# A hybrid decoder layer on eight cores: x, the residual, head 0's weights and y stored as one block per transfer

### Which function is being tuned?

```
h   = RMSNorm(x)
P   = h @ W_in                    # [q | k | v] and [u | g]
A   = DiffAttn(q, k, v)           # 4 heads, two softmax maps per head, ALiBi
R   = RG-LRU(conv4(u)) * gelu(g)
x   = x + concat(A, R) @ W_out
x   = x + relu(RMSNorm(x) @ W_up)^2 @ W_down
y   = RMSNorm(x)
```

### What was edited?

The host now writes four tensors in another order. `xf` becomes [8, 4, 128, 2, 512]: chunk, part, partition, the part's two row groups, 512 positions; so each of the 32 loads reads one contiguous block of 512 KB, and in it each partition's 4 KB are contiguous. `xo` becomes [4, 128, 8, 512] (one block of 2 MB per load, 16 KB per partition), head 0's weights get a tensor of their own, `wqk0` [2, 128, 4, 384] (768 KB per load, 6 KB per partition), and `yT` becomes [4, 4, 128, 2, 512] (512 KB per store). The on-chip side of every transfer is as it was: contiguous 4 KB (x) and 6 KB (weights) per partition, but pieces of 2 KB for `x1T`, where the residual and y lie.

```diff
-    xf = din("xf", [D, T])
-    xo = din("xo", [D, TO])
+    xf = din("xf", [8, 4, 128, 2, 512])
+    xo = din("xo", [4, 128, 8, 512])
+    wqk0 = din("wqk0", [2, 128, 4, 384])
...
-    yT = nc.dram_tensor("yT", [D, TO], F32, kind="ExternalOutput").ap()
+    yT = nc.dram_tensor("yT", [4, 4, 128, 2, 512], F32, kind="ExternalOutput").ap()
...
             e.dma_start(out=xst[s][:, 2 * q:2 * q + 2, :],
-                            in_=xf_v[:, 2 * q:2 * q + 2, c * 512:(c + 1) * 512]).then_inc(S_x[s][q], 16)
+                            in_=xf[c, q]).then_inc(S_x[s][q], 16)
...
-                e.dma_start(out=w0[:, 4 * half:4 * half + 4, :],
-                            in_=wqkv_v[0, :, 4 * half:4 * half + 4, :]).then_inc(S_w0[half], 16)
+                e.dma_start(out=w0[:, 4 * half:4 * half + 4, :], in_=wqk0[half]).then_inc(S_w0[half], 16)
...
-                e.dma_start(out=x1T[:, :, tsl], in_=xo_v[:, :, tsl]).then_inc(S_x1[tt], 16)
+                e.dma_start(out=x1T[:, :, tsl], in_=xo[tt]).then_inc(S_x1[tt], 16)
...
-                    e.dma_start(out=yT_v[:, 2 * q:2 * q + 2, tsl], in_=x1T[:, 2 * q:2 * q + 2, tsl]).then_inc(S_y, 16)
+                    e.dma_start(out=yT[tt, q], in_=x1T[:, 2 * q:2 * q + 2, tsl]).then_inc(S_y, 16)
```

More of the change, by code:

```diff
@@ L369, in build_program @@
     qaug = din("qaug", [NH, 4, 4, 2, 512], BF)
-    yT = nc.dram_tensor("yT", [D, TO], F32, kind="ExternalOutput").ap()
-    xf_v = xf.rearrange("(c p) t -> p c t", p=128)
-    xo_v = xo.rearrange("(c p) t -> p c t", p=128)
-    yT_v = yT.rearrange("(c p) t -> p c t", p=128)
+    yT = nc.dram_tensor("yT", [4, 4, 128, 2, 512], F32, kind="ExternalOutput").ap()
     wu_v = wu.rearrange("(c p) n -> p c n", p=128)
@@ L1512, in _prep_shared @@
         "wqkv": np.ascontiguousarray(wqkv),
+        "wqk0": np.ascontiguousarray(wqkv[0].reshape(2, 4, 128, 384).transpose(0, 2, 1, 3)),
         "wu": np.ascontiguousarray(w_in[:, 1536:2048]),
@@ L1559, in _in_maps @@
         m = dict(sh)
-        m.update({"xf": xs, "xo": np.ascontiguousarray(xT[:, own]), "pvec": p, "cbf": cbf, "kaug": kaug,
+        xs = np.ascontiguousarray(xs.reshape(4, 2, 128, 8, 512).transpose(3, 0, 2, 1, 4))
+        xo = np.ascontiguousarray(xT[:, own].reshape(8, 128, 4, 512).transpose(2, 1, 0, 3))
+        m.update({"xf": xs, "xo": xo, "pvec": p, "cbf": cbf, "kaug": kaug,
                   "qaug": qaug})
@@ L1576 @@
         b = core // 2
-        out[b, owns[core], :] = np.asarray(res.results[core]["yT"], np.float32).T
+        y = np.asarray(res.results[core]["yT"], np.float32)
+        out[b, owns[core], :] = y.transpose(0, 4, 1, 3, 2).reshape(TO, D)
     return out
```

### What did one profiled run look like?

How to read it: one execution, slowest core, us unless ns; L and a number is a source line. 1 busy time by engine, 2 the same in 40 slices (tenths; PEclk the granted TensorE clock), 3 DMA queues, 4 the chain that set the end, 5 groups by cost and what they waited for, 6 DMA issues and landing times.

```text
span 1146.9 us, 22975 instructions; the slowest of 8 cores (1141.3 to 1146.9 us)
## 1 busy us (share of the span) xinstructions
PE 1059.8 (92%) x7464; PEld 590.2 (51%) x7464; DVE 690.7 (60%) x1375; ACT 592.0 (52%) x766; POOL 156.5 (14%) x216
## 2 busy tenths in 40 slices
PE   4889979999998999989999989999999999999993
PEld 1456556656665656656664534444444444444441
DVE  2777668987888888788534445433344344333465
ACT  3678878778887788877763433201310231023232
POOL 2001050000200000200302015301310221030000
PEclk7989999999999999999999999999999999999998
DMA  8861130000100000100548006502420332040036
GB/s 242 265 176 51 44 103 3 2 23 1 37 2 3 23 2 2 37 3 2 149 124 269 4 28 187 142 12 76 146 74 1 109 111 74 1 120 1 1 98 196
DMA packets 45858, 84.49 MB, mean 74 GB/s; under 512 B 4016, under 2 KB 8496, under 8 KB 45744
## 3 DMA queue, kind: packets, MB, share of 16 engines
q1 hardware_dynamic: 45744, 83.01, 24.8%
HBM read 74.61 MB, written 8.39 MB: 72 GB/s over the span
## 4 chain that ended last, share of the span: by engine, by line
PE 68%; DVE 16%; issue 6%; DMA 4%; ACT 2%; POOL 1%; DVEq 1%; SPq 1%; ACTq 0%; POOLq 0%
PE PS L908 18%; PE P L966 18%; PE PS L715 6%; PE P L735 6%; PE P L853 4%; PE P L785 4%; PE P L798 3%; PE P L759 3%; DVE area_l L1274 3%; DVE area_l L1303 2%; PE P L772 2%; DVE hT L1398 2%; DMA attn_mixT<-wqkv 1%; PE P L818 1%; DVE area_l L1298 1%
## 5 line engine op out<-in xcount | busy, mean ns | idle before, releaser
L1126 ACT ACTIVATE QT<-PS 128x512 f32<-128x512 f32 x128 | 76.1, 597 | 303.2 <-PE PS L908 297.0
L983 ACT ACTIVATE pt<-PS 128x1024 bf16<-128x1024 f32 (+2 forms) x197 | 171.4, 893 | 55.2 <-PE P L735 20.7
L715 PE MATMUL PS<-QT,KT 68*128 68x512 bf16 (+3 forms) x640 | 166.9, 348 | 12.1 <-ACT pt L983 8.2
L1448 DVE TENSOR_TENSOR hT<-P,hT 128x512 f32<-128x512 f32 x128 | 87.9, 691 | 120.3 <-PE P L966 120.3
L966 PE MATMUL P<-attn_mixT,Vr 128*128 128x512 bf16 x512 | 131.4, 379 | 2.1 <-DVE hT L1448 2.1
L966 PE MATMUL P<-lru_mixT,area_w 128*128 128x512 bf16 x512 | 131.4, 379 | 0.0
L983 ACT ACTIVATE attn_mixT<-PS 128x1024 bf16<-128x1024 f32 (+3 forms) x123 | 108.6, 898 | 17.8 <-PE PS L715 9.5
L908 PE MATMUL PS<-area_l,area_w 128*128 128x512 bf16 x512 | 111.2, 379 | 0.0
L735 PE MATMUL P<-Vr,pt 128*128 128x129 bf16 x1336 | 104.4, 220 | 1.8 <-DVE att L1183 1.0
L735 PEld LDWEIGHTS P<-Vr,pt 128*128 128x128 bf16 x1336 | 87.0, 97 | 25.5 <-issue 3.3
L1391 DVE SCALAR_TENSOR_TENSOR lru_mixT<-PS,QT 128x512 bf16<-128x512 f32 x64 | 44.2, 691 | 66.3 <-ACT QT L1126 66.3
(11 more groups left out here) (120 smaller groups left out, 1549.6 us busy)
## 6 DMA issues: line engine op xcount, KB each, us to landing
wst<-wup SPq DMA_DIRECT2D x64, 256.0 KB, 3.4
wst<-wdn SPq DMA_DIRECT2D x64, 256.0 KB, 3.2
area_l<-xf SPq DMA_DIRECT2D x20, 512.0 KB, 11.9
hT<-xo SPq DMA_DIRECT2D x4, 2048.0 KB, 14.2
yT<-hT SPq DMA_DIRECT2D x16, 512.0 KB, 5.2
wst<-wqkv SPq DMA_DIRECT2D x24, 192.0 KB, 2.6
lru_mixT<-xf SPq DMA_DIRECT2D x8, 512.0 KB, 11.4
wst<-wout SPq DMA_DIRECT2D x16, 256.0 KB, 3.5
```

The source lines that it names most:

```text
L715: i = e.matmul(out[:, col0:512], lhsT=kT, rhs=QT[0:68, n % 2, m, col0:512], start=True, stop=not diag)
L983: e.activation(out=pt[place][:, :, col0:512], in_=PS[p % 2][:, :, col0:512], func=AF.Exp).then_inc(S["exp"], 1)
L1126: e.activation(out=sqm[ui % 2], in_=P[ui % 4][:], func=AF.Square).then_inc(S["upsq"], 1)
L1448: e.tensor_tensor(out=x1T[:, fc, tsl], in0=P[4 + di % 4][:], in1=x1T[:, fc, tsl], op=ALU.add).then_inc(S["x2add"], 1)
```

### What were the times without the change?

| | us |
|---|---|
| median of 3 runs (lowest, highest) | 1147.89 (1147.24, 1148.96) |
| the profiled execution, as timed | 1147.91 |
| its span on the slowest core (core 1) | 1146.9 |
| spans of the other cores | 1141.3 to 1146.7 |
| TensorE busy on core 1 | 1059.8 (92%) |

### Faster or slower?

Change in run time: -0.42%.

| | before | after |
|---|---|---|
| median of the runs, us | 1147.89 (5 runs, 1147.24 to 1149.20) | 1143.64 (5 runs, 1142.02 to 1145.24) |
| ratio, with its 95% interval | | 0.9958 [0.9944, 0.9972] |
| the profiled execution, as timed | 1147.91 | 1145.24 |
| its slowest core | 1146.9 (core 1) | 1144.2 (core 6) |
| mean of its eight spans | 1144.8 | 1139.8 |

The change gained 4.25 us, 0.4%. The profiled execution of the changed kernel is the slowest of its five, and in it one core stands out: core 6 at 1144.2, the next at 1141.0. So I compare means over the eight cores, and rows of core 1, which is also the core of the rows before.

A forecast was written before the change was run, and what follows sets the result against it. TensorE was busy 92% of 1146.9 us, so layout could act only at waits, chiefly the start with its full DMA engines. Start 2.8, chunk 6 0.6 and end 0 made 3.4 us off 1147.91: 1144.5 us, range 1139.5 to 1149.0.

The forecast's parts named there:

- What bounds the start: First 30 us: DMA engines full; head 0's second weight half lands last, then GpSimd's scaling, with hT of chunk 0 beside.
- The cap by the second path: Start: hT of chunk 0, complete 0.9 us ahead of GpSimd's end, limits TensorE's gain to 4.9 us.
- The start's term: Loads of x and head 0's weights: about 90 fewer packets per engine at 31 ns each save 2.8 us.
- The sign named for this: Start: a rate unchanged at 270 to 290 GB/s with half the packets would show the forecast wrong on packets.
- The argument against addresses: Later weight windows: with 2 KB packets, contiguous wu is no faster (121 ns) than wup at a 16 KB pitch (112 ns).
- The rule on pitches: Start: the skill's slowdown at large power-of-two row pitches would make the full 4.9 us due; wu and wup speak against it.
- the layout removes the stalls: Rival: start near 390 GB/s, 4.9 us; chunk 6 gives 1.5, clock up to 1.6; 1140 to 1141.5 us; chance 0.18.
- Chunk 6: Wait for chunk 6 of x behind the first attention unit: half the packets save 0.6 us, bounds 0 and 1.5.
- The end: Last stores: they keep their 2 KB packets; gain between 0 and 0.3 us, taken as 0.
- The residual: Residual's loads, covered by the last head's matmuls: no wait behind them in any view, costed at nothing.
- chunk 1 crowds out the weights: Rival at the start: chunk 1 queued whole by about 8 us, second weight half 3.7 us later, 1151 us; chance 0.12.
- bytes, not packets: Rival: engines wait for memory, 4 KB packets wait twice as long as 2 KB; gains 0 to 1 us, 1147.4; chance 0.30.

The follow-up runs named there:

- the repeat: The changed kernel run once more, unchanged, on one chip beside other kernels: median 1144.20 us, ratio 0.9959 to the kernel before.
- the move: Against the changed kernel, SyncE's loads of chunk 6 moved ahead of the third attention unit's constants: median 1139.09 us against 1144.20.

### Why was the prediction right, and where it was not?

The time, 1143.64, lies in the range and 0.9 us from the 1144.5 forecast, and "faster by over 0.2%" came true. The mechanism behind the largest term did not.

- **What bounds the start** was read rightly. The engines were full, the second weight half ended last, GpSimd's scaling behind it, and the path over hT of chunk 0 just beside; both moved by 3.5 us as means and TensorE followed. On core 1 hT now ends at 21.68 and GpSimd at 23.19. The cap by the second path never came into play.
- **The start's term, 2.8 us, is the step that failed.** It was 90 packets times 31 ns, "waiting goes with packets". Measured: 3.5 us, and none of x's part of it is due to packets. x with 2 KB packets in blocks wins as much as with 4 KB (13.0 and 12.9 us at the last square), and 4 KB packets at a pitch of 32 KB win nothing (16.4). The sign named for this, the rate unchanged at 270 to 290 GB/s with half the packets, could not show in the changed kernel, where packets and addresses change together; it shows in the kernel with the weights alone, 272 GB/s with 1239 packets in place of 1979. The cost was in the distance between rows: padding from 16 to 20 KB brings 2.4 us of the 3.0. Of the 3.5 at the scaling about 2.3 come from x (21.5 to 19.2) and 1.1 from the weights, whose new layout alone had brought nothing; for these 1.1 packets are not excluded. That the size came out near was luck: the middle value was taken for a mechanism that has no part in what x gained.
- **The argument against addresses was misread.** The prediction set wu, one block, beside wup, a 16 KB pitch, and found 121 and 112 ns for 2 KB. But those windows have shares of 63 and 28%, so the engines were idle for a good part of them, and they differ in tensor and size as well. x has its cost where all sixteen run at once, share 98% and more. A comparison at low load can't exclude a cost at full load. The trace of before had no pair of layouts at full load; x itself, in the earlier trace rows and in the 24 to 44 us window after, now gives one: 112 ns per 2 KB before, 20 x 16 x 0.999 / 6.95 x 2.048 = 94 after.
- **The rule on pitches.** The Trainium skill (DMA: Bandwidth & Descriptors, Latency and other measured facts) has copies slower at large power-of-two pitches, from 512 KB to 8 MB, and a pitch of 4 MB padded by 4 KB back at the full rate; it gives an aliasing of streams that move in step as the inferred cause. The runs agree in direction, and already at 16 KB: 272 to 299 GB/s with the same 4 KB of padding. No run here shows the cause. The prediction held that rule possible at 0.18, as "the layout removes the stalls"; its price of 4.9 us at the start and 390 GB/s was too high, since the blocks reach 316 GB/s. The Trainium skill's 3 cycles per packet (DMA: Bandwidth & Descriptors, Why small descriptors are slow (HBM only)) make, by an estimate, a difference of 2% between 2 and 4 KB; 312 and 315 GB/s fit that.
- **Chunk 6, 0.6 us.** From issue to first square 4.9 us became 4.4, TensorE's stall 4.4 became 3.9 (3.6 in the repeat): the size was about right. The reason stays open. Within one profile the stall runs from 3.4 to 5.5 us over the cores before and from 2.9 to 4.7 after, and as a mean it is 4.4 us with the padded rows and 4.2 with the blocks of 2 KB, where x comes early at the start, but 4.0 with 4 KB packets at the 32 KB pitch and 3.8 in the full change with 2 KB packets. The granted clock behind it gave 0.3 us at most: 4.1 us were won at the square, 4.4 at u.
- **The end, 0 us.** It was held at nothing because the stores keep their packets, and bounded at 0.3 because core 7 stood 0.3 us behind core 1. They do keep them, and yet the wait fell by 0.6 to 0.8 us on average and became even over the cores, 3.0 to 3.5 us in the profile. So the term was mis-sized, by the same wrong idea that packets are what counts. The bound of 0.3 also took the two cores of one execution for fixed, where another core is the slowest in the next. What of it reached the slowest core is not measured: y alone has a ratio whose interval runs from a gain of 2.3 us to none.
- **The residual**, costed at nothing, was read from too few cores. On core 1 no wait for it appears. On core 4 of the kernel before VectorE's first add onto it waits 2.4 us, and TensorE stands 0.44 us behind that add:

```profile
DVE hT L1335 <- DMA hT<-xo: 2.4, 1, 2.4
```

```profile
599.99 1.02 PE L853 MATMUL P<-attn_mixT,area_w 128*128 128x512 bf16 x4 [0.44 <-DVE hT L1335]
```

  In the changed kernel VectorE waits 1.3 to 1.4 us on cores 0, 3 and 5, and TensorE does not stand behind it. So the layout did not take this wait away, and zero was near only because TensorE hardly loses by it.
- **The rival "chunk 1 crowds out the weights"** had its sign: SP was done with chunk 1 at 8.1 us, "by 9". Its consequence did not come, the weights landed at 17.3 on core 1. So chunk 1 was queued early and did not delay the weights beyond what they gained.
- **The rival "bytes, not packets"** falls with a rate of 316 GB/s.
- **The slowest core.** The mean span of the profiled execution fell by 5.0 us and the median time by 4.25. The slowest of eight is drawn in part by the clock, as core 6 was, and so need not follow the mean. It is no rule that it gets less: on the chip of the repeat the mean spans fell by 4.8 us and the medians by 4.7.

### What carries over to other kernels?

When many DMA engines read rows at once, look at the distance between rows in memory before the size of the packets: a pitch of 16 or 32 KB cost a tenth of the rate here, and 4 KB of padding gave back most of it where a relayout by the host is not to be had. Judge such a cost only in a window as full as the one in question. And where a load stands in a hand-written queue behind a wait that isn't its own, moving it can be worth as much as making every load faster: on one chip the medians went from 1148.93 to 1144.20 us by the layouts, and to 1139.09 by the move.

### What did the runs show of the hardware that was not expected?

- From 8 to 20 us, with x and head 0's weights loading on all eight cores, the rate per core is 272 and 267 GB/s with rows of x at a pitch of 16 and 32 KB, 299 at 20 KB, 297 at 4 KB, and 291 and 299 in blocks with packets of 2 and 4 KB (312 and 315 in the full change).
- Head 0's weights in rows of 1.5 KB, already one block, cost 1.1 us more than in runs of 6 KB, but only once x lay in blocks; before that the same edit moved nothing (21.6 against 21.5 us).
- Writes of 2 KB pieces to rows 8 KB apart left cores 0 and 1 waiting 5.6 and 5.7 us for their last stores, and to blocks 3.3 and 3.4; the other pairs had 3.0 to 4.6 before and 3.0 to 3.5 after. In other profiles of the old layout it was cores 2 and 3 or 4 and 5 that waited over 5 us; with blocks no core waited over 3.7.
- SP issued chunk 1's four loads in 3.00 us, where it had been held for 9.01. About half of this goes with the packets ahead of them: larger packets for the weights alone, which leave the rate at 272 GB/s, bring it to 5.86 on core 1. The blocks of 2 KB, with as many packets as before and a higher rate, bring it to 6.81, so the rate counts as well.

```profile
7.94 5.86 SPq L522 DMA_DIRECT2D area_l<-xf  x4
```

```profile
5.99 6.81 SPq L520 DMA_DIRECT2D area_l<-xf  x4
```
